# A mirrored Fourier product with turned weight rows, in a fused two-layer transformer and Fourier/MLP block

**Trace summary.** One profiled execution on the slowest core, in us unless ns is written; L12 is line 12 of the kernel. 1 busy time (PEld: TensorE's weight loads), 2 busy tenths in 40 slices (PEclk: granted clock), 3 DMA queues, 4 the chain that ended last, 5 costly groups with the idle time before them and its releaser, 6 DMA issues.

```text
span 1668.7 us, 22311 instructions
## 1 busy us (share of the span) xinstructions
PE 1660.4 (100%) x8954; PEld 1435.3 (86%) x8954; DVE 1192.3 (71%) x1298; ACT 857.1 (51%) x1215; POOL 24.8 (1%) x42
## 2 busy tenths in 40 slices
PE   9999999999999999999999999999999999999998
PEld 8899888888989988888888888888888888888886
DVE  6888778887878777788688678776655556546655
ACT  7676656444646655544464554434443344334443
POOL 0000000000100000000000000000000000000000
PEclk9999999999999999999999999999999999999999
DMA  9688787997778777799649478887555655666553
GB/s 335 209 296 273 241 267 241 320 364 274 242 254 289 245 238 261 231 352 364 222 154 355 148 235 293 295 285 250 180 190 188 199 180 200 213 190 190 188 202 127
DMA packets 218679, 408.15 MB, mean 245 GB/s; under 512 B 9392, under 2 KB 87888, under 8 KB 217808
## 3 DMA queue, kind: packets, MB, share of 16 engines
q1 hardware_dynamic: 216496, 403.50, 71.3%
q10 hardware_dynamic: 2080, 3.22, 0.5%
HBM read 404.58 MB, written 2.11 MB: 244 GB/s over the span
## 4 chain that ended last, share of the span: by engine, by line
PE 95%; DVE 2%; issue 1%; DMA 1%; ACT 1%; POOL 0%; SPq 0%; POOLq 0%; ACTq 0%; DVEq 0%
PE banks L479 94%; DMA X<-in_x 1%; PE banks L1732 1%; DVE wlo L475 1%; PE banks L1694 0%; DMA raw<-in_w_mk 0%; ACT whi L468 0%; DVE msq L1103 0%; PE banks L1703 0%; DVE X L1145 0%; DVE xn L1417 0%; PE banks L1890 0%; DVE sinT L1121 0%; POOL sc L690 0%; DVE meml L1127 0%
## 5 line engine op out<-in xcount | busy, mean ns | idle before, releaser
L475 DVE TENSOR_TENSOR wlo<-raw,whi 128x1024 fp32r<-128x1024 f32 (+2 forms) x561 | 663.9, 1189 | 372.1 <-ACT whi L468 369.2
L468 ACT ACTIVATE whi<-raw 128x1024 fp32r<-128x1024 f32 (+2 forms) x561 | 573.1, 1030 | 571.1 <-PE banks L479 520.0
L479 PE MATMUL banks<-H,whi 128*128 128x512 f32 x2048 | 659.5, 398 | 0.7 <-DVE H L1103 0.7
L479 PEld LDWEIGHTS banks<-H,wlo 128*128 128x128 f32 x2048 | 384.9, 188 | 88.5
L479 PE MATMUL banks<-whi,Y 128*128 128x512 f32 x1472 | 455.6, 389 | 0.0
L479 PE MATMUL banks<-H,wlo 128*128 128x256 f32 x2048 | 402.7, 278 | 0.0
L479 PEld LDWEIGHTS banks<-whi,Y 128*128 128x128 f32 x1472 | 276.3, 188 | 57.4
L479 PEld LDWEIGHTS banks<-H,whi 128*128 128x128 f32 x2048 | 317.1, 189 | 1.7 <-issue 0.8
L479 PE MATMUL banks<-wlo,Y 128*128 128x512 f32 x768 | 298.8, 389 | 0.0
L1184 DVE SCALAR_TENSOR_TENSOR modacc<-modw,cvx,modacc 128x1024 f32<-128x1024 f32 x188 | 240.5, 1279 | 12.3 <-DMA modw<-in_w_mod 12.3
L479 PEld LDWEIGHTS banks<-wlo,Y 128*128 128x128 f32 x768 | 144.2, 188 | 29.9
(11 more groups left out here) (232 smaller groups left out, 1343.4 us busy)
## 6 DMA issues: line engine op xcount, KB each, us to landing
modw<-in_w_mod SPq DMA_DIRECT2D x192, 512.0 KB, 6.4
raw<-in_w_in SPq DMA_DIRECT2D x72, 1024.0 KB, 5.4
raw<-in_w_mlp_in SPq DMA_DIRECT2D x64, 1024.0 KB, 5.5
raw<-in_w_mlp_out SPq DMA_DIRECT2D x64, 1024.0 KB, 5.0
raw<-in_w_o SPq DMA_DIRECT2D x32, 1024.0 KB, 6.9
raw<-in_w_fnet SPq DMA_DIRECT2D x16, 1024.0 KB, 7.1
raw<-in_w_mv SPq DMA_DIRECT2D x7, 1024.0 KB, 6.7
raw<-in_w_mk SPq DMA_DIRECT2D x6, 1024.0 KB, 6.2
```

The lines of the kernel that those rows point to most:

```text
L468: nc.scalar.activation(hi_part(step, n), raw[u % RAW][:, (step % 2) * n:(step % 2) * n + n], ACT.Copy).then_inc(hi_ready, 1)
L475: nc.vector.tensor_tensor(wlo[u % RAW][:, part], raw[u % RAW][:, part], hi_part(step, n).bitcast(F32), ALU.subtract).then_inc(lo_ready, 1)
L479: return nc.tensor.matmul(o, a, b, start=start, stop=stop, skip_group_check=True)
```

**Timings so far.**

| | before |
|---|---|
| median of 3 runs | 1669.82 us (1669.65 to 1670.01) |
| span of the profiled execution | 1668.7 us |
| PE busy | 1660.4 us (100%) |
| PE weight loads busy | 1435.3 us (86%) |
| DVE busy | 1192.3 us (71%) |
| ACT busy | 857.1 us (51%) |
| DMA | 408.15 MB, mean 245 GB/s |
| PE in the chain of work that ended last | 95% |

**Reference program.**

```python
def fourier_mix(h):                      # h: 1 x 256 x 2048
    hg = h.astype(F32).reshape(B, L, 8, 256)
    return jnp.fft.fftn(hg, axes=(1, 3)).real.reshape(B, L, D).astype(h.dtype)
...
sh1, sc1, g1, sh2, sc2, g2 = jnp.split((silu_c @ w_mod[i] + b_mod[i])[:, None, :], 6, axis=-1)
h_lat = modulate(rms_norm(x, norm_g[i, 0]), sh1, sc1)
y_lat = fourier_mix(h_lat) @ fnet_w_out[slot]                  # 2048 x 2048
x = x + g1 * rms_norm(y_lat, norm_g[i, 1])
x = x + g2 * rms_norm(sqrelu_mlp(modulate(rms_norm(x, norm_g[i, 2]), sh2, sc2), w_mlp_in[i], w_mlp_out[i]), norm_g[i, 3])
```

**Modification.** The product uses the mirror. `w_fnet`'s rows above the middle of each group are written in turned order to `w_back` in memory by 16 copies during the layers. Of each unit half the rows now come from `w_fnet` and half from `w_back`; VectorE adds them (`added`). The first half of a unit (the sum) is multiplied with both token tiles (`both_half`), the second (`w_back` alone) with one (`back_half`), and the tiles are the sum and the difference of the two results (`both_parts`). The row of each group that has no mirror is a small product of its own (`zero_at`, `zero_y`, `zero_w`). Tile 0 is in turned token order: X's tile 0 is turned in memory (`turn_rows`) for the residual, the next norm's transposes turn it back (`flip`), and X's tile 0 is turned once more for the end. The ring has six buffers in this stage. The modulation passes of this stage move to other steps of the layers (`MOD_MORE`). Cut to its core:

```diff
+MOD_MORE = ({62, 63, 77, 84, 97, 98, 128, 139, 140, 141}, {21, 61, 62, 63, 77, 84, 97, 98})
...
-            if (18 <= s < 139 and s not in HEAVY or l and s in (3, 6, 7)) and l * LH + s < BY_TOKEN[0] - 3:
+            if (18 <= s < 139 and s not in HEAVY or s in MOD_MORE[l] or l and s in (3, 6, 7)) and l * LH + s < BY_TOKEN[0] - 3:
                 yield l * LH + s
-    for s in range(1, 22):
-        if s % 8:
...
+FN_SLOTS = (0, 1, 2, 3, 4, 5, 0, 1, 2, 3, 0, 1, 4, 5, 2, 3)
+SLOT = [u % RAW for u in range(FN_H // 2)] + list(FN_SLOTS) + [u % RAW for u in range(ML_H // 2, END_H // 2)]
+assert ML_H // 2 - FN_H // 2 == len(FN_SLOTS)
+IN_TWO = range(FN_H // 2, ML_H // 2)
+TURN = [sum((2 if v in IN_TWO else 1) for v in range(u + 1) if SLOT[v] == SLOT[u]) for u in range(len(SLOT))]
+BEFORE = [max([v for v in range(u) if SLOT[v] == SLOT[u]], default=None) for u in range(len(SLOT))]
+TURNED_N, MIXED_N = (1, 2, 4, 6), (3, 5, 7, 8)
+def fourier_unit(step):
+    return (step - FN_H) // 2
+BACK_AT = tuple(range(8, 16)) + tuple(range(LU + 3, LU + 11))
+TURN_ROWS = ((1, 32), (32, 64), (64, 96), (96, P))
...
+            def load_back(sp, j):
+                p0 = 8 * j
+                src = w_fnet.rearrange("(g r) n -> g r n", r=2 * P)[:, 2 * P - 1 - p0:2 * P - 9 - p0:-1, :]
+                sp.dma_start(w_back[:, p0:p0 + 8, :], src).then_inc(stored, 16)
...
+            def turn_rows(k):
+                p0, p1 = TURN_ROWS[k]
+                src = as_stored[P - p0:P - p1:-1, :]
+                sp.dma_start(by_engine(turned[p0:p1, :]), by_engine(src)).then_inc(x_in[0], 16)
+                if k == 0:
+                    sp.dma_start(by_engine(turned[0:1, :]), by_engine(as_stored[0:1, :])).then_inc(x_in[0], 16)
+            sp.wait_ge(x_new, 2 + 2)
+            sp.dma_start(as_stored[:, :], X[:, 0, :]).then_inc(x_in[0], 16)
+            for i in range(16):
+                u = FN_H // 2 + i
+                if i == 4:
+                    sp.wait_ge(half_used, FN_H)
+                if 1 <= i <= 4:
+                    sp.wait_ge(x_in[0], 32)
+                    turn_rows(i - 1)
+                if i == 5:
+                    sp.wait_ge(pow_set, 6)
+                    for c in range(3):
+                        sp.dma_start(zero_raw[32 * c:32 * c + 8, :], w_fnet.rearrange("(g r) n -> r g n", r=2 * P)[0]).then_inc(vec_in, 16)
+                    sp.wait_ge(f_lo, MIXED_N[3])
+                if i == 7:
+                    sp.wait_ge(token_done, 2)
+                    sp.wait_ge(x_in[0], 112)
+                    sp.dma_start(X[:, 0, :], turned[:, :]).then_inc(x_in[0], 16)
+                two, cols = slice(2 * (i % 4), 2 * (i % 4) + 2), slice(512 * (i // 4), 512 * (i // 4) + 512)
+                load_unit(sp, u, slot(u, 4, 512)[:, 0:2, :],
+                          w_fnet.rearrange("(g r) n -> r g n", r=2 * P)[1:P + 1, two, cols])
+                if i == 0:
+                    sp.wait_ge(stored, 16 * len(BACK_AT))
+                sp.dma_start(slot(u, 4, 512)[:, 2:4, :], w_back.rearrange("g p n -> p g n")[:, two, cols]).then_inc(raw_in[SLOT[u]], 16)
+                load_mods(2 * u - MOD_LEAD)
...
+                        if q == 0 and n == 3 and i == 0:
+                            sp.wait_ge(x_new, 8)
+                            sp.dma_start(as_stored[:, :], X[:, 0, :]).then_inc(x_in[0], 16)
+                        if q == 0 and n == 4:
+                            sp.wait_ge(x_in[0], 144)
+                            turn_rows(i)
+                        if q == 0 and n == 6 and i == 0:
+                            sp.wait_ge(x2_xn, 2)
+                            sp.wait_ge(x_in[0], 224)
+                            sp.dma_start(X[:, 0, :], turned[:, :]).then_inc(x_in[0], 16)
...
+            def turned_hi(i):
+                act.wait_ge(f_mix, i + 1)
+                nc.scalar.activation(Hhi[:, 2 * i:2 * i + 2, :], mix[:, i % 2, :, :], ACT.Copy).then_inc(f_hi, 1)
+            for i in range(4):
+                act.wait_ge(f_ps, i + 1)
+                if i >= 2:
+                    act.wait_ge(f_lo, TURNED_N[i - 2])
+                nc.scalar.activation(flat(pq[:, i % 2, :, :]), bank(i), ACT.Copy).then_inc(f_pq, 1)
+                act.wait_ge(f_pq, i + 1)
+                if i == 0:
+                    act.wait_ge(sel_set, 5)
+                nc.scalar.activation(Hhi[:, 8 + 2 * i:10 + 2 * i, 1:P], pq[:, i % 2, :, P + 1:], ACT.Copy, scale=2.0).then_inc(f_hi, 1)
+                if i:
+                    turned_hi(i - 1)
+            turned_hi(3)
+            act.wait_ge(f_ps, 5)
+            zy = bank(7)[:, 0:P + 1]
+            nc.scalar.activation(zero_y[:, :, 0], zy[:, 0:2], ACT.Copy)
+            nc.scalar.activation(zero_y[:, :, 1:], zy[:, 2:].unsqueeze(1).broadcast_to([P, MT, P - 1]), ACT.Copy).then_inc(f_hi, 1)
...
+            def back_copied(n):
+                if n < 3:
+                    act.wait_ge(half_used, FN_H + 8 * n + 8)
+                else:
+                    act.wait_ge(token_done, 3)
+                if n >= 2:
+                    act.wait_ge(both_out_of, n - 1)
+                nc.scalar.activation(back[:, n % 2, :], bank(7 - 4 * (n % 2) - (n + 1) % 2)[:, :], ACT.Copy).then_inc(back_out, 1)
             for s in range(32):
-                if FN_H + s + AHEAD < ML_H and s >= 2:
+                if s and FN_H + s + AHEAD < ML_H:
                     split_hi(act, FN_H + s + AHEAD)
                 if s and s % 8 == 0:
+                    back_copied(s // 8 - 1)
+                if s > 8 and s % 8 == 1:
                     n = s // 8 - 1
-                    act.wait_ge(half_used, FN_H + s)
-                    row_squares([acc[n % 2][:, t * 512:(t + 1) * 512] for t in range(MT)], n)
+                    act.wait_ge(both_out_of, n + 1)
+                    row_squares([otok[:, t, n * 512:(n + 1) * 512] for t in range(MT)], n)
                     act.wait_ge(row_sq, 2 * (4 * DEPTH + n) + 2)
                     act.sem_inc(acc_act, 1)
+            back_copied(3)
             for t in range(MT):
-                token_end(1, t)
-                row_square(acc[1][:, t * 512:(t + 1) * 512], 3, t)
+                act.wait_ge(both_out_of, 3 + t + 1)
+                row_square(zlast[:, t, :], 3, t)
...
+                if stage:
+                    tt(otok[:, t, 1536:], a[:, t, :], gain[:, 1536:], ALU.mult).then_inc(row_out, 1)
...
+            def added(i):
+                u = FN_H // 2 + i
+                dve.wait_ge(raw_in[SLOT[u]], 16 * TURN[u])
+                tt(raw[SLOT[u]][:, 0:1024], raw[SLOT[u]][:, 0:1024], raw[SLOT[u]][:, 1024:], ALU.add).then_inc(both_added, 1)
...
+            def mixed(i):
+                dve.wait_ge(f_pq, i + 1)
+                if i >= 2:
+                    dve.wait_ge(f_hi, MIXED_N[i - 2])
+                    dve.wait_ge(f_lo, MIXED_N[i - 2])
+                both_out, both = mix[:, i % 2, :, :], pq[:, i % 2, :, :]
+                even, odd = both[:, :, 2:P + 1], both[:, :, P + 1:]
+                nc.vector.tensor_copy(both_out[:, :, 0:P + 1:P], both[:, :, 0:2])
                 tt(both_out[:, :, 1:P], even, odd, ALU.subtract)
-                tt(both_out[:, :, SEQ - 1:P:-1], even, odd, ALU.add).then_inc(f_mix, 1)
-            def mixed_rest(g):
-                dve.wait_ge(f_hi, g + 1)
-                two = fourier_tiles(g)
-                tt(Hlo[:, two, :], mix[:, g % 2, :, :], Hhi[:, two, :].bitcast(F32), ALU.subtract).then_inc(f_lo, 1)
-            split_lo(dve, FN_H)
-            split_lo(dve, FN_H + 1)
-            for g in range(KT // 2):
-                feature_halves(g)
-                if g in (5, 6):
-                    mixed(g - 5)
-            for g in (2, 3):
-                mixed_rest(g - 2)
-                mixed(g)
-            for g in (2, 4, 6):
-                mixed_rest(g)
-                mixed_rest(g + 1)
-                split_lo(dve, FN_H + 2 + g // 2 - 1)
-                if g < 6:
-                    mixed(g + 2)
-                    mixed(g + 3)
+                tt(both_out[:, :, P + 1:], even, odd, ALU.add).then_inc(f_mix, 1)
+            def turned_rest(i):
+                dve.wait_ge(f_hi, TURNED_N[i])
+                own = slice(8 + 2 * i, 10 + 2 * i)
+                nc.vector.scalar_tensor_tensor(Hlo[:, own, 1:P], pq[:, i % 2, :, P + 1:], 2.0, Hhi[:, own, 1:P].bitcast(F32),
+                                               ALU.mult, ALU.subtract).then_inc(f_lo, 1)
+            def mixed_rest(i):
+                dve.wait_ge(f_hi, MIXED_N[i])
+                own = slice(2 * i, 2 * i + 2)
+                tt(Hlo[:, own, :], mix[:, i % 2, :, :], Hhi[:, own, :].bitcast(F32), ALU.subtract).then_inc(f_lo, 1)
+            added(1)
+            for s in range(4):
+                split_lo(dve, FN_H + s)
+            for i in range(4):
+                mixed(i)
+                turned_rest(i)
+                if i:
+                    mixed_rest(i - 1)
...
+            def both_parts(n):
```

(194 more changed lines are left out.)

108 lines of the change are left out of this document (57 added, 51 removed).

**Outcome.** New time over old: 1.0022, so close to no change.

The changed kernel takes 1673.53 us (median of 20 runs, 1670.65 to 1677.56), the kernel before 1669.91 us beside it (1669.53 to 1671.09): ratio 1.0022, 95% interval 1.0016 to 1.0029. Its own runs now spread over 7 us, those of before over 1.6 us. The profiled execution is the fourth quickest of the 20 (1671.74 us), and its span is 1.1 us longer than the profiled one of before, so its trace shows less than the median loses.

The account below looks back on a forecast made before the run. TensorE was taken to bound the kernel. The terms -21.9 + 1.8 + 3.7 + 8 + 4.6 + 1 summed to -2.8 us, giving 1667.0 us, 8 in 10 between 1662 and 1672.5 us.

Parts of the forecast that it names:

- Waits in the last columns, +8 us: Last 512 columns of the product: TensorE waits for VectorE's splits; last backward half ends near 13.5 us, not 5.5.
- The forecast's list of VectorE's work: Last 512 columns: 7 splits and additions at 1.22 us and 4 passes at 0.68 us, 11.3 us in all.
- the 1.06 us that it gave ScalarE at the start: Last 512 columns: ScalarE's 1.06 us precedes VectorE's 11.3 us, making some 12.3 us.
- The matmuls: Fourier stage's product: 288 of 384 matmuls of 512 columns remain, at 0.228 us each: -21.9 us.
- The rows without a mirror: Fourier stage: 8 added matmuls (+1.8 us) and 16 unrounded ones of 129 columns (+3.7 us).
- The longer end, +4.6 us: Fourier stage's end: VectorE turns to tile 1 some 4 us late and adds there: +4.6 us on 8.9 us.
- The layers, "perhaps 1 us, an estimate": Layers: the 18 or so moved modulation passes and 8 MB copied in memory cost perhaps 1 us.
- The clock: After idling in the last columns and at the end, TensorE runs what follows at half clock: +3 us, outside the sum.

**Why the prediction was wrong.**

The forecast was 1667.0 us, slightly faster, with 1672.5 us as the upper end; the kernel takes 1673.5 us, slower than before. Its sum was -21.9 us for a quarter fewer product matmuls, +1.8 and +3.7 us for the rows without a mirror, +8 us of waits in the last 512 columns, +4.6 us at the end of the stage, +1 us in the layers. Two steps failed: the price of the layers, and the clock, which stood in no term.

- **The main cause of the outcome**: the 20 us of matmuls that the mirror saves are spent again, first of all by the order of the last 512 columns. All four backward halves (the halves of a unit that come from `w_back` alone) stand first there. That asks for eight split halves in 5.5 us, and VectorE, in order behind its additions, delivers them in 13. The stretch took 14.6 us instead of 5.5. With the backward halves put between tile 0's and nothing else changed, the kernel took 1666.65 us, 6.9 us less, and was faster than before (ratio 0.9981, 0.9972 to 0.9990). The second cause is the added work in the layers, 4.3 us.
- **Waits in the last columns, +8 us**: right in mechanism and nearly in size, +9.1 us in the trace. The forecast's list of VectorE's work left out two splits, those of the first backward half and of the half behind it, which still had to be done at 912.29 us (2.4 us); the 1.06 us that it gave ScalarE at the start did not come. That VectorE keeps up elsewhere held too: the first three groups ran without a wait in the changed kernel's trace (50.7 us for 222 matmuls).
- **The matmuls**: right, at 0.228 us each as before. The rows without a mirror cost 3.2 us of transforms, where 3.7 were forecast: their 16 small products took 3.5 us (the trace has two records for each of these unrounded ones), and the 32 others 0.3 us less than before.
- **The longer end, +4.6 us**: +5.2 us. VectorE came to tile 1 3.9 us after its products were done, as forecast; 0.8 us more came from the half clock.
- **The layers, "perhaps 1 us, an estimate"**: this step failed. It was not worked out from a row. The copies alone, added to the old kernel, cost 3.0 us (1673.08 against 1670.07 us). Between 435 and 460 us the weights loaded beside them landed after 11.2 us in the middle and not 5.9, ScalarE waited up to 5.9 us for one, where before it waited for none, and TensorE then waited 1.6 us for VectorE. The moved modulation passes alone cost 1.5 us (1671.53 us), 0.9 of it a wait of TensorE for VectorE, and both together 4.3 us (1674.46 against 1670.15 us).
- **The clock**: kept out of the sum and named only as a way to the slower side. It belonged in the sum. In the three traces with the new stage and the old dummy matmuls, TensorE ran at half clock for much of 940 to 950 us, and the 17 dummy matmuls, no longer than a wait before (4.1 us), took 6.1 to 6.8 us and delayed the MLP by 0.8 to 2.5 us. With the wait ahead of them filled they took 4.1 us again, the clock fell behind the next wait instead, and the time did not change. The new stage is worth 2.6 us in the profiled run, 0.7 us in the medians (1673.53 - 1669.91 against 1674.46 - 1670.15), and the forecast had 3.8.
- **The clock of the single runs**: it bears on this difference. It was 1.000 before, 0.997 in the profiled run of the changed kernel and 0.9955 in the mean of its 20, so the usual run lacks some 2.5 us of full clock more than the trace shows. Within the 20, the ten quicker have a mean of 1672.1 us and 0.9959, the ten slower 1675.3 us and 0.9950: 1.5 us of full clock beside 3.2 us of time. So the clock goes with the loss and with the spread of 7 us but does not account for all of it, and the rest stays open. Nor is all withheld clock lost time: the half clock in the last columns (922 to 925 us) only shortened the wait behind it.

In sum the layers took 3.3 us more than forecast and the stage 3.1 us more, on a forecast gain of 2.8 us. The two parts are sure to about 2 us only, by the intervals of the two kernels compared.

**What to carry to other kernels.**

When matmuls are saved at an engine that is always busy, look at what the engine behind it must deliver in the shortest stretch, not on average: here VectorE kept up in three groups of columns and cost 9.1 us in the fourth, and an order of matmuls that spreads the requests gave back 5.1 of them in the trace and 6.9 us in the time. Work moved "off the path" into a full stretch is not free: price it by the loads beside it and by how late they may land, or add it alone to the old kernel and time it. Compare the profiled run with the spread of the timed ones before its stages are priced: here one trace was of a quick run and another of the slowest of ten. And dummy matmuls that fill a wait are on the path as soon as the clock under them falls.

**What the runs showed of the hardware.**

- Copies of 512 KB from memory to memory, one beside each weight unit of 1 MB, nearly doubled the landing time of those units between 435 and 460 us (5.9 to 11.2 us in the middle), while the core's DMA moved 294 GB/s from 430 to 460 us, below the 366 GB/s that a slice of the same kernel's page reaches. From 70 to 95 us the same kind of copies took it from 4.6 to 6.2 us.
- The granted clock after a stretch in which TensorE waited again and again is not the same each time. After the waits of 912 to 926 us in the changed kernel and the same ones in two others it was at half (1.2 GHz) for some 3 us in one, for nearly 7 us in another and at full (2.4 GHz) in the third; after the next wait, of 2.2 to 2.7 us, it was at half in all three where TensorE had only transposes and four-column matmuls behind it. The Trainium skill ("TensorE: Matmul & The Clock Gate", section "What's actually happening") says that the clock has these two levels, that the lower one is the default and that activity releases it. It also says that the number of slow matmuls at the start of one kernel differs from run to run. The traces agree on the levels: from 921 to 929 us, microsecond by microsecond, they show 0.50 and 1.00, and values between only where the clock changes. For the differing length they show a case in the middle of a kernel, the one above, in one trace of each of three kernels.
